# Another order of turns between two token sets, and other PSUM banks, in a decoder layer on eight cores

### What is the reference?

```python
x = x + 0.5 * rmsnorm(swiglu(rmsnorm(x, g1), w_gate, w_up, w_down), g2)     # tag f0, inner width 2816
z_x, z_g, z_v, z_gate = split(rmsnorm(x, g3) @ w_in)                        # tag mx
xc = causal_dwconv4(z_x);  h = rg_lru(xc)                                   # a scan over the tokens
c = causal_dwconv31(z_v * sigmoid(z_gate)); y_conf = silu(layernorm(c))
x = x + rmsnorm(concat(gelu(z_g) * h, y_conf) @ w_out, g4)
x = x + rmsnorm(memory_attention(rmsnorm(x, g5), k, v) @ w_o, g6)           # tag at, 4 heads, 256 memory tokens
x = x + 0.5 * rmsnorm(swiglu(rmsnorm(x, g7), w_gate2, w_up2, w_down2), g8)  # tag f1
```

### Which lines change?

The strings `TURNS` and `BANK_TURNS` are replaced. Every generator still takes the same number of turns, with the same instructions in them; only the order in which an engine takes the turns of different generators differs, and with it the order in which slabs are first asked for, and the bank of each accumulation group. The first lines and the last lines of each string (the middle is left out) are:

```diff
@@ BANK_TURNS
-    "012345012340512345010102435435043504504504501243501243021354213405321212142142051342051320541320541320513420134520352140352104530145230142"
...
+    "012345012345012345012345012345012354012354012354012354012354012354012354012354012354012354012354012354013524013524013254013254012354012350"
...
@@ TURNS
     "tensor": turns(
-        "a10b4a6b4a6b4a6b8ab9a7mb6m2bmb2m5b8a8mama7b4ab2a5ba6b3a2ma2mbab4ab4a7b4a10b6a3b2a5b4a3b7ab3a4b4a5b6a5b2a3b2a2b4a2b2aba5ba3b3ab7a8b11ab2a2b"
...
-        "3aba3b2a3baba3b4ab5ab3a7b5a7bab7a11ba5b2a2b6ab3ab4a3b3ab8a5b6a8b3aba6b3a5b3ab2a9b10a3b8ab2a5b3a7b2ab2a2b2ab7ab7aba7b7a6b2a3b7ab"),
+        "a8b8a3b2ab5a2b7aba2baba3b2ma2ba8b2a2babam4a2bmbm3b4ab2ab5mba3ma5bab5ab2aba2babab3a12mamabab4a6ba2b3a11b7aba5b5abab3abababa2b2a4b11a2b2a3b3"
...
+        "a21b2abab2a2b2ab12ab3a7b3aba3baba8b6a15b6ab2ab4abababab6ab5ab2ab3a2ba2baba3b3a6b2a10b3ab2aba4b3a2b2a2b2a2b4ab2ab27abababa9ba2ba8ba2ba3ba3b"
+        "ab12"),
     "scalar": turns(
-        "a9b5ib3a4ba5b4ab7ma3m5am3b3m5b2mb3m2a3mama4b3a6b2a4b2a2m2ba5bab3a2b2ab4e2ab3ac5ebeabc4bcf2bdabd4ae2f2c3ac3db2d5eaef2c2acbc3abd2cde2d3fcac2"
...
-        "b2a5ba2b2ab6a2b2abab2aba3ba2b5a"),
+        "a7ia2b9a2b4ab3ababm8a2bma5babam4abm4b3ab3mama3b3ababab2a6m2a2ba3ba5bab2ab2abab3abe2b2c2acbc2beaeb2f2c6ad2bae2d3f2bd2bd4f2acbc5d2abe2c2adcd"
...
+        "2ab10ababa3ba3ba2b2ababababababab2a3ba3ba7b6ab2ab4aba3b4ab3a2bababa3baba2bab3ab3abab2ab2a5ba2b2ababab2ab14ababa9ba2ba3b7"),
     "vector": turns(
-        "a10ba3b6ebia3b10a5m4bm4abm3b2mb3mb2m3a3m2a5b3a5m2a11b2ab3a2beb2e3fab8c2a2cbfc2eb3fe2f2adadcde3bcbcaf2c2bd2bfe2deac2afcf2c2b2cd2e3adaf2c2ae"
...
-        "bd3ae3d2c4b2f2cdfc3becbd2c2dcdf3cd2cda2d3a3d2a2fa2da8d2a3da2db4ab19a16b16a8b8a16b4a2b3a2b2a2ba2b4abab11a9b6ab3abab2a8b8"),
+        "eia8b8abab2ab4aba2bam7bma4ba2bm4ambm3b2ab3mba2ma3b3a2m2a16b2a2beb3ababfe3b5cb3acab2cfe2b2ecfcfcfa2de2deb2df3db2d2f2cacacfdc2e3cbdbca2dcdc2"
...
+        "3e3cacacfc2f2dbdbd3e3cf3cec3dcb2cdfc4f2dcda2d3a9dfa3d2a5da4d6b23a16b8a2b6a3b2a3b8a16b3abab3aba6b7ababababab3ab14aba5ba9b8"),
     "sync": turns(
-        "m3b7ab3a4b4a"),
+        "m3b8abababa2b2ab"),
```

More of the change, by code:

```diff
@@ L28 @@
 BANK_TURNS = (
-    "012345012340512345010102435435043504504504501243501243021354213405321212142142051342051320541320541320513420134520352140352104530145230142"
-    "513513405140231540231231235412504123104120543120431204305305423425142154354013540252512521315321514024345301243043053450312401042140412405"
-    "312405312405312405310532534210321534012534013401304104251302451302413024530125430125430153153153123521352154545432153245345345231452314502"
-    "340125342534234203521521403153240531431250431204350124351240351240352050104302514324324323203232323253510435143514325105410510313254025410"
@@ L33 @@
[L33 to L36, removed]
@@ L37 @@
-    "054213421053420142153421543024350204302130451302415234012351321531240254052450240253140253140253140253145310254130421534201534201534205341"
-    "201524013524013524013524015324105342103542103521035210353535325323241035241041304132054132013013501351403251420135413250134")
+    "012345012345012345012345012345012354012354012354012354012354012354012354012354012354012354012354012354013524013524013254013254012354012350"
+    "123450123450123014523014532014532510342534012534012530241503241532045043125431250435014352103425031425015034120352305203041430134104301435"
@@ new lines @@
+    "201435201435201435203525124503142053142053142053140253140523140253140253140253140253142503412530412530412530412530412530412530412530412530"
+    "412530415320415320415320415320415320415320415320453102453102534021534102315402315420315420315420315420315420315420315420315420315420315420"
+    "315420315420315240135402135402315402315402315042315042315420134520145320145324032043201543201453104531024531024305310245314205314012543012"
+    "345012401354021354021040342510342023323235121312535123152403152403152403152403215401534250123450123450123450231425031450231425031425031425"
@@ new lines @@
+    "301425301425301425301425301425301425301425301425301425301425301425301425301453014523145021453021453021453021543012543012543021543021543021"
+    "543021543021543021543021543021543021543021543021543021543205413205413205412051234025314205314203145203145203142053102543102415243105243152"
+    "304213504135041532014530241305241035421035403215423105423213203120354120342340320435120435120435120435120435143520134502134502134502134052"
+    "134053214051320451320451320451320451320451324051324051324051324051324051324051324051324051324051324051324051324053240152340")
@@ L57 @@
     "tensor": turns(
-        "a10b4a6b4a6b4a6b8ab9a7mb6m2bmb2m5b8a8mama7b4ab2a5ba6b3a2ma2mbab4ab4a7b4a10b6a3b2a5b4a3b7ab3a4b4a5b6a5b2a3b2a2b4a2b2aba5ba3b3ab7a8b11ab2a2b"
-        "5a13baba3b2ababa2b2a2b2abab2ab8aba7b4a5b2a4b6a13babab2a3b8s3asasabs2asab7ab6a2babab6a3b3sa5s5a11babab2ab4a5b7a2b2sb14sbsba3sb2a5sa8b4a4bsb"
-        "3sb2s2b5a3b2a8ba6b5a2bab10a3sa2s3a3bs4b2sb5a9b6ab4ab9a3ba11b4ab2ab5a9b3a2ba5bab6a6b2ab4a2b2a7bab9a7ba9b8a7b2a6b2ab10ab4a4b4a2b5a8b9a5ba6ba"
-        "4b3a2b3aba5bab5a3b12aba9b2a5b2a2b3a4baba4b11a8b6a12b4a4ba7ba5b2a4b2ab22ab4a3b6aba7b2a6bab3a5b4a8b5a2b16a3bab3a4ba9b4abab4a2b4ab2a4b2a3ba4b"
@@ L62 @@
-        "aba4b2ab3ab6a7b3a2ba8b3a5b3a2b2a6b14a4ba5ba4b3a4b6a4b18a10ba6b4ab4a3b9a9b3a4b4a2ba8b6a3b7a3b2a5b7a6b2a3b4a3b6a2b4a5ba6b7a7b5ab2a2b11a9ba5b"
-        "3aba3b2a3baba3b4ab5ab3a7b5a7bab7a11ba5b2a2b6ab3ab4a3b3ab8a5b6a8b3aba6b3a5b3ab2a9b10a3b8ab2a5b3a7b2ab2a2b2ab7ab7aba7b7a6b2a3b7ab"),
-    "scalar": turns(
-        "a9b5ib3a4ba5b4ab7ma3m5am3b3m5b2mb3m2a3mama4b3a6b2a4b2a2m2ba5bab3a2b2ab4e2ab3ac5ebeabc4bcf2bdabd4ae2f2c3ac3db2d5eaef2c2acbc3abd2cde2d3fcac2"
[L66 to L71, removed]
-        "b2a5ba2b2ab6a2b2abab2aba3ba2b5a"),
@@ L73 @@
-    "vector": turns(
-        "a10ba3b6ebia3b10a5m4bm4abm3b2mb3mb2m3a3m2a5b3a5m2a11b2ab3a2beb2e3fab8c2a2cbfc2eb3fe2f2adadcde3bcbcaf2c2bd2bfe2deac2afcf2c2b2cd2e3adaf2c2ae"
[L75 to L78, removed]
-        "bd3ae3d2c4b2f2cdfc3becbd2c2dcdf3cd2cda2d3a3d2a2fa2da8d2a3da2db4ab19a16b16a8b8a16b4a2b3a2b2a2ba2b4abab11a9b6ab3abab2a8b8"),
+        "a8b8a3b2ab5a2b7aba2baba3b2ma2ba8b2a2babam4a2bmbm3b4ab2ab5mba3ma5bab5ab2aba2babab3a12mamabab4a6ba2b3a11b7aba5b5abab3abababa2b2a4b11a2b2a3b3"
@@ new lines @@
+        "a5b2a4b7a2ba3b6a10ba4bab3abab11aba7ba2b2a6baba2b2a3b2aba2bab8a4b2aba3b3aba4ba3b5a2ba2ba15b4ab7sb4s2b2sasb2as2ab6sab3a2babsababsbsbababs2a3"
+        "saba2b2a7baba5b4a4b14a2b2a3sasasasa2b2ab2asb4a3bab2aba2b3a5s2b3sabsb4a2b2ab2a2ba5b6aba6b5as2basb2sba2bas2a2s2a2sab3a3b3ab2a4b12ab2abab2a17"
+        "b2aba11b5a2babab5ababababab2ab3a7bab4a2bab4ababab3a5b4a3ba5b4a3b2a3baba5b9a3b8a5b2a4b4ab5a2b2a5b5abab3ab2a3ba10bab6a2b4a2b3a3b8a4bababa12b"
+        "2ababa2ba2babab9ab6a5ba2ba11bab2a4b4a12b3abab3abababab6ab2ab8ab5a2ba2ba2ba2b3a2ba2ba7b4a7b2a5b7a3bab6a3b12ab2a13b5ab6abab3abab6a11bab4a2b2"
@@ new lines @@
+        "a6b3a3ba7b2a2ba2ba2b2a3b2a5b13a3b4a3b19ab3aba11b2aba11baba4b4ab7a6ba2b3a2ba11b7aba5b4a2b12abab3a3b5aba8baba2b2a2ba2b10a13ba2b6ab2a3b2a3b12"
+        "a21b2abab2a2b2ab12ab3a7b3aba3baba8b6a15b6ab2ab4abababab6ab5ab2ab3a2ba2baba3b3a6b2a10b3ab2aba4b3a2b2a2b2a2b4ab2ab27abababa9ba2ba8ba2ba3ba3b"
+        "ab12"),
+    "scalar": turns(
+        "a7ia2b9a2b4ab3ababm8a2bma5babam4abm4b3ab3mama3b3ababab2a6m2a2ba3ba5bab2ab2abab3abe2b2c2acbc2beaeb2f2c6ad2bae2d3f2bd2bd4f2acbc5d2abe2c2adcd"
+        "3c3e2f2abd2bd4c2acf2c3d2b2deded2c2a2c4e2ac3e2f2c3bc2d2bdcd2cdcfcfd2fbfdcd3ad3ad3a3da8b2a3b2a2b4abab2ab2ab3aba2ba2ba3ba2b3a2bababab2a2b2aba"
+        "3ba9b11sb2sb2absasab3aba2babsab2abababsa2basa2ba2b2ab4ab2a5ba2b7abasasa2b2absbababab2a3sb2sb2ab2a4b3a3b3asaba2sab2a3sa2sbab2ab3ab3a2b6ab2a"
+        "ba8ba6b3a2b4ababab2a4b2a2baba2ba4babab2ab4abab2aebebc2abce2c2bab2c2baf2c4bd3ed2ef2c2ba2c4d2badfdfd2e2d2b2c2adc4f2d3abed2ebd4cabcf2c4e2caca"
+        "c4dbad2ed3ef2bd2c2bdcde2d2c2f2cbdcdcf2dcd3c3d3cd4a7ba9bab3ab3abab2abab4ab2aba2ba2ba2bababab2ab2abababa9ba6b3abab3ababab3ab2ab2ab4abababa3b"
+        "a2babab3ab2ab4a2b2a5ba3b4a2b3ab6aba6b6ab2ab3a7ba4ba3ba2b2a2babab6a2ba4ba2b7a2b2ab9ab2a6b2a8b2aba4ba2ba2bab2ababab2ab2ebebc2b2cae2c2babc2bc"
+        "3f2cbd2bd3abf2ad2ebed4f2bc2ac4e2ac2d2abdcd3c3e2f2abd2bd4c2ac4e2abc2acfc3fad2bd2ed2ef2bc3ecec2d2c2bcdfc3d2fdfcbd3afdad2a3da2da9dad3ada2b4ab"
+        "2ab10ababa3ba3ba2b2ababababababab2a3ba3ba7b6ab2ab4aba3b4ab3a2bababa3baba2bab3ab3abab2ab2a5ba2b2ababab2ab14ababa9ba2ba3b7"),
@@ new lines @@
+    "vector": turns(
+        "eia8b8abab2ab4aba2bam7bma4ba2bm4ambm3b2ab3mba2ma3b3a2m2a16b2a2beb3ababfe3b5cb3acab2cfe2b2ecfcfcfa2de2deb2df3db2d2f2cacacfdc2e3cbdbca2dcdc2"
+        "df3dbde3d3cbac2f3cacd2e3dcacadc2e3cdcb2c4ef3cedbdbcdcd3f3c3dca2d2afa2d3a6d3a6da2dab2a3b21a16b15a2ba6bsbsbsb3sb2sa8s2b2a8b6a7b8ab7aba2sasab"
+        "ab3a2bababa2sb2sab2ab3sa3sa5bs2bsba8b3ab2ab8a2b7aba9b2a6b2abab9a18b3eb3a2b2fe3cab5abcb2ecebebfb2caf3c2badbd2e3f2cacafcdc2b2df3de2deca2cb2d"
```

(3 more changed lines are left out.)

### Where does the old version spend its time?

One profiled execution on the slowest core, in us unless ns is written; L12 is line 12 of the kernel. 1 busy time (PEld: TensorE's weight loads), 2 busy tenths in 40 slices (PEclk: granted clock), 3 DMA queues, 4 the chain that ended last, 5 costly groups with the idle time before them and its releaser, 6 DMA issues.

```text
span 2023.4 us, 41715 instructions; the slowest of 8 cores (2007.6 to 2023.4 us)
## 1 busy us (share of the span) xinstructions
PE 1840.2 (91%) x14744; PEld 1205.6 (60%) x14744; DVE 872.7 (43%) x1989; ACT 1005.5 (50%) x1975; POOL 220.6 (11%) x421
## 2 busy tenths in 40 slices
PE   5999899789899989999779999989999987999993
PEld 2565567555577766767556566656656755556661
DVE  2130667855342142077755521142126786543203
ACT  3222567786533331268787621341146888772121
POOL 1110111101212111011100010001110110000100
PEclk9999999879899989999989999999999998999996
DMA  9795978905999899659835466375764872544612
GB/s 184 135 155 93 153 115 145 149 12 95 184 153 172 148 184 175 115 83 164 146 60 112 88 98 109 64 168 96 123 113 69 148 131 44 86 82 76 111 34 71
DMA packets 78073, 234.92 MB, mean 116 GB/s; under 512 B 8080, under 2 KB 25360, under 8 KB 77456
## 3 DMA queue, kind: packets, MB, share of 16 engines
q0 software_dynamic: 60048, 208.53, 62.8%
q1 hardware_dynamic: 17824, 23.71, 4.0%
HBM read 428.78 MB, written 13.38 MB: 219 GB/s over the span
## 4 chain that ended last, share of the span: by engine, by line
PE 77%; DMA 6%; DVE 6%; ACT 6%; issue 4%; SPq 0%; DVEq 0%; ACTq 0%; POOL 0%; POOLq 0%
PE ps L413 47%; PE ps L467 15%; PE ps L563 5%; DMA TX_b<-x_in 3%; DMA ring<-taps 3%; PE ps L530 2%; PE ps L435 1%; PE ps L428 1%; ACT L189 1%; DMA ring<-wgu 1%; PE ps L422 1%; PE ps L517 1%; PE ps L506 1%; DVE x_a L1030 1%; DVE yg_a L1028 1%
## 5 line engine op out<-in xcount | busy, mean ns | idle before, releaser
L413 PE MATMUL ps<-yg_a,ring 128*128 128x384 bf16 x2976 | 515.9, 332 | 8.7 <-ACT Cp_a L792 7.4
L413 PE MATMUL ps<-yg_b,ring 128*128 128x384 bf16 (+1 forms) x2976 | 449.6, 309 | 2.5 <-ACT TX_a L839 2.2
L413 PEld LDWEIGHTS ps<-yg_a,ring 128*128 128x128 bf16 x2976 | 294.6, 99 | 207.7 <-issue 20.6
L413 PEld LDWEIGHTS ps<-yg_b,ring 128*128 128x128 bf16 x2976 | 289.5, 98 | 144.0 <-issue 3.4
L1040 DVE TENSOR_TENSOR big_b<-Cp_b,ps 128x384 bf16<-128x384 f32 (+1 forms) x132 | 66.5, 508 | 306.5 <-PE ps L413 241.3
L189 ACT ACT_TABLE_LOAD x141 | 180.9, 1283 | 3.5 <-PEq L225 1.1
L792 ACT ACTIVATE Cp_b<-ps 128x384 f32<-128x384 f32 (+1 forms) x132 | 59.4, 455 | 244.1 <-PE ps L413 217.4
L467 PE MATMUL ps<-big_a,ring 128*128 128x384 bf16 x1056 | 179.6, 326 | 0.0
L792 ACT ACTIVATE Cp_a<-ps 128x384 f32<-128x384 f32 x132 | 63.4, 490 | 201.2 <-PE ps L413 170.9
L467 PE MATMUL ps<-big_b,ring 128*128 128x384 bf16 (+1 forms) x1056 | 161.3, 308 | 0.0
L1040 DVE TENSOR_TENSOR big_a<-Cp_a,ps 128x384 bf16<-128x384 f32 x132 | 71.0, 551 | 195.7 <-PE ps L413 146.7
(11 more groups left out here) (269 smaller groups left out, 2485.4 us busy)
## 6 DMA issues: line engine op xcount, KB each, us to landing
ring<-wgu POOLq DMA_DIRECT2D x132, 512.0 KB, 11.1
ring<-wd POOLq DMA_DIRECT2D x66, 512.0 KB, 9.0
ring<-win POOLq DMA_DIRECT2D x48, 512.0 KB, 9.5
ring<-taps POOLq DMA_DIRECT2D x48, 512.0 KB, 8.5
ring<-wout POOLq DMA_DIRECT2D x24, 512.0 KB, 11.2
ring<-kTs POOLq DMA_DIRECT2D x16, 512.0 KB, 9.9
ring<-vs POOLq DMA_DIRECT2D x16, 512.0 KB, 10.6
ring<-taps POOLq DMA_DIRECT2D x24, 256.0 KB, 6.5
```

The source lines that it names most:

```text
L413: ins = pe.matmul(out, l, m, start=(k == 0), stop=(k == n - 1))
```

### How long did it take before?

| quantity | value |
|---|---|
| time, median of 3 runs | 2019.74 us (2019.08 to 2023.34) |
| the profiled execution's own time, and its span | 2023.34 us, 2023.4 us |
| TensorE busy | 1840.2 us (91%) |
| ScalarE busy | 1005.5 us (50%), 141 table loads in it, 180.9 us |
| VectorE busy | 872.7 us (43%) |
| mean granted TensorE clock, core 1 | 0.952 of full speed |
| TensorE busy in 0 to 100 us | 77.55 us |
| TensorE busy in 1000 to 1100 us, 1600 to 1700 us | 75.92 us, 77.60 us |
| TensorE busy in 1900 to 2023 us | 88.29 us |

### What happened to the run time?

New time over old: 0.9882, so faster.

The new kernel took 1998.84 us (median of 4 runs, 1992.11 to 2001.65) where the kernel before took 2021.54 us beside it: ratio 0.9882, 95% interval 0.9858 to 0.9906, so 22.7 us less.

A forecast was written before the change was run, and what follows sets the result against it. The prediction took TensorE to bound the kernel, busy in nearly every slice; start +7, end -10 and middle -2 us summed to -5 us, forecasting 2015 us, range 1993 to 2040 us.

The forecast's parts named there:

- Only TensorE's idle time: Whole span: TensorE is the bound and its work unchanged, so only its idle time and clock loss after gaps move time.
- Start: Kernel start: a's gate 0 begins at about 36 us, not 18.6, behind all eight sums of b; +7 us.
- End: Last slice: a's 8.8 us on VectorE and its reciprocal root hide under b's last twelve TensorE turns; -10 us.
- Middle: Between start and end, said to be unreadable from the order: -2 us, with a wide doubt.
- Mixers: Ground for the middle's -2 us: slightly shorter runs of a, banks more even, around the 30.5 us silu wait.
- The strongest way to the other side: Three mixers: more waits between sets, half as much again as 30.5 us, giving 2032 us; slower overall had chance 0.40.

### Why was the prediction right in direction and too small by far?

The main causes of the 22.7 us are two things at the seams of the schedule, where the third pass begins and at the end, and a third spread over the middle. The input of set b for the third pass is no longer loaded behind a store that waits: with SyncE's order alone changed, TensorE lost 0.1 instead of 9.7 us where the third pass begins, and the kernel took 2018.0 us where the one before took 2030.7 us (both on another chip than the 22.7 us). And set a ends early enough that its last scale and add lie under b's matmuls: with the end alone changed, 18.8 instead of 35.0 us passed from the start of the last matmul to the end, and the kernel took 2013.8 us, again beside 2030.7 us. With both and nothing else, the mean span of the cores fell from 2016.0 to 1997.2 us (1998.5 us in a second profile; over all runs on the one chip, from 2018.5 to 1997.8 us); the new kernel has 1988.0 us. The other 9 to 10 us are the net of the rest of the order and the banks: some 15 us won in the three mixers and 2 us at a bank near the end, 4 to 5 us lost at the start and 2 us between 600 and 850 us. What in the order brings these about was not isolated.

The prediction said 2015 us, 5 us less, within 1993 to 2040 us. Step by step:

- Only TensorE's idle time, and what the clock loses after a gap, can move. This held: busy time 1840.2 and 1832.7 us, and the mean granted clock rose with the idle time's fall, from 0.952 on the profiled core to 0.965.
- Start, +7 us, since a's first 48 matmuls now wait for b's last input. The mechanism is in the trace (first gate of a at 38.6 instead of 18.3 us), and the term measured +4.6 us: at 40 us 6.6 us less work was done than before, at 100 us 4.6 us less, for the kernel before lost more in between. Its reckoning was too simple, though: with 32 of these matmuls put ahead of b's partial sums again in the new kernel, the time was 2000.3 us (new kernel: 1998.8), so nothing was won. Work done in a gap counts only if enough is left to cover the next one, here b's norm, and the clock, granted at half in the gap, came back later (at 52.5 instead of 47.7 us on the profiled cores).
- End, -10 us, since a's scale and add get under b's last matmuls. Mechanism right, size off: -16.1 us. VectorE's 9.05 us for a and a's reciprocal root were foreseen. Not foreseen were the table load of 1.28 us that a's earlier root takes with it, and some 4 to 5 us of SyncE at the very end (with SyncE's order alone changed the end shrank by 4.8 us), where before both large stores and five small ones left in one row.
- Middle, -2 us, since it could not be read. This is the step that failed. It measured -16.5 us (sum of all stretches from 200 us to the last matmul). Of that, 9.4 us, where the third pass begins, could have been read ahead: the diff shows that SyncE's old string gives a four turns in a row, a's store of the second pass among them, ahead of b's load for the third. SyncE works in order, and the store can't go before a has finished. The prediction named the string nowhere. With the load alone put back behind the store in the new kernel, 7.0 us were lost again in the same 50 us.
- Mixers: the guess that a's shorter runs and a more even round of banks help a little was right in sign, and in sign only. 7.2, 2.3 and 3.3 us less were lost in the three against the kernel before. The wait for the silu (an activation function, on ScalarE) of a's convolution channels, on which the guess rested, fell from 30.5 to 17.5 us on the profiled cores, but not where the most was won: in the first mixer it was 10.4 us before and 11.2 us in the new kernel (mean of the cores), and what went away there was a wait of 5.9 us for the slabs of the convolutions' taps. In the second it fell by 8.8 us, and a wait of 10.1 us for VectorE came in. How much is due to runs of a, to banks or to how far a is ahead of b was not isolated. (At the end of the first feed-forward layer b ended 22.9 us behind a before, 16.6 us after.)
- The strongest way to the other side, more waits in the mixers, did not happen. Between 600 and 850 us, outside them, 5.7 us more were lost, for which no term stood; with SyncE's order alone changed it was 2.7 us more.

The direction came out as forecast because the end was larger than the start. But the sum had missed its second largest term. The range held the time as it was drawn for doubt in the middle, not because the middle was understood.

### What carries over to other kernels?

Read the string or program of the quietest engine first: an engine that only issues transfers can hold up the whole chip if a load stands behind a store that waits, and in this kernel the place of one load in SyncE's order was worth 7 to 9 us. Then read the two seams of a schedule, where nothing overlaps by itself: let one of two streams finish early enough that its last norm, its table load and its store lie under the other's matmuls. Work put into a gap is won only if it was not what covered the next gap.

### What did the runs show of the hardware that was not expected?

Issuing a transfer is not of constant cost for SyncE. Four loads of b's input (0.39 MB each, 128 partitions by 2 rows of 384 fp32) took 1.90 us to issue when alone, and 15.26 us behind a's 1.57 MB store (12.07 us with the order of loads put back in the new kernel). At the end the six issues behind b's store took 8.3 us in the kernel before (2012.12 to 2020.41 us, a's store among them), and with SyncE's order alone changed 4.9 us for the five small ones, a's store gone out 9 us earlier (2008.68 to 2013.57 us).

The landing was later still. Median us from issue to landing (last number), for the late loads of the kernel before and the store ahead of them:

```profile
y_out<-x_a SPq DMA_DIRECT2D x1, 1536.0 KB, 30.3
TX_b<-x_in SPq DMA_DIRECT2D x4, 384.0 KB, 28.0
```

and for the same loads in the new kernel, with no store ahead:

```profile
TX_b<-x_in SPq DMA_DIRECT2D x4, 384.0 KB, 6.8
```

The first of the four, issued 0.6 us behind the store, landed 1.0 us behind it, and the other three followed at 1.0 us each. So a late load is late twice, by its place and by what is ahead of it. The DMA engines were over 90% busy in nearly all of that stretch, with weights too; how much of the delay is the store's and how much the weights' was not isolated.

The Trainium skill, Perfetto Trace Analysis, section "Tensor Engine Instruction (MATMUL, LD_WEIGHTS)", states that ScalarE and VectorE are strictly first in, first out. The trace agrees: in the kernel before ScalarE stood 10.96 us at b's first square of the third pass until 1344.02 us, with a's silus behind it, and TensorE, which stood ahead of b's partial sums, did nothing for 5.91 us.
